# A grouped-query attention stage with two key/value heads side by side in the partition halves, in two groups of 16 units instead of four of 8

**Profiler page.** The page is one execution under the profiler, slowest core; times in us unless marked ns, Lnnn a source line. Parts: engine busy times, 40 slices in busy tenths (PEclk is TensorE's granted clock), DMA queues, the critical chain, the costliest instruction groups (busy, mean ns, idle before and its releaser), DMA issues.

```text
span 4105.7 us, 58595 instructions
## 1 busy us (share of the span) xinstructions
PE 3914.7 (95%) x20636; PEld 3301.4 (80%) x20636; DVE 1970.6 (48%) x3203; ACT 1489.8 (36%) x2438; POOL 1744.0 (42%) x2117
## 2 busy tenths in 40 slices
PE   7999999999989989999999999999989999999998
PEld 6887899999877768887777788788867777887887
DVE  5566552333456663335647623622466475225225
ACT  3222221111245532223646633322255465333223
POOL 2122133333321026665642354566646423545665
PEclk9999999999989999999999999999999999999999
DMA  4444211121110013222121122222211211322222
GB/s 175 153 140 138 90 57 62 62 66 61 52 36 21 16 44 103 97 97 88 42 77 57 57 98 91 74 98 97 92 62 42 77 55 64 103 87 77 95 96 98
DMA packets 92843, 328.30 MB, mean 80 GB/s; under 512 B 10336, under 2 KB 12640, under 8 KB 92640
## 3 DMA queue, kind: packets, MB, share of 16 engines
q1 hardware_dynamic: 91024, 323.61, 23.9%
q10 hardware_dynamic: 1616, 1.90, 0.2%
HBM read 323.38 MB, written 2.10 MB: 79 GB/s over the span
## 4 chain that ended last, share of the span: by engine, by line
issue 44%; PE 28%; POOL 23%; DVE 4%; ACT 1%; POOLq 0%; DMA 0%; DVEq 0%; SPq 0%; ACTq 0%
POOL Wl L277 22%; PE psum L1255 9%; PE psum L1256 8%; PE psum L1257 8%; PE psum L1417 1%; PE psum L1295 1%; POOL stage L313 0%; DVE hand L2202 0%; DVE S L2202 0%; POOLq L284 0%; DVE Ph L2211 0%; PE psum L1459 0%; DVE Pl L2451 0%; DVE Ql L3221 0%; PE psum L1312 0%
## 5 line engine op out<-in xcount | busy, mean ns | idle before, releaser
L277 POOL TENSOR_TENSOR Wl<-raw,Wh 128x256 fp32r<-128x256 f32 x2040 | 1625.7, 828 | 2312.2 <-ACT Wh L439 2312.2
L439 ACT ACTIVATE Wh<-raw 128x1024 fp32r<-128x1024 f32 x510 | 540.0, 1059 | 1594.2 <-PE psum L1257 1570.8
L1255 PE MATMUL psum<-Hh,Wh 128*128 128x512 f32 (+1 forms) x2704 | 1029.2, 381 | 42.2 <-DVEq L2245 13.4
L1256 PE MATMUL psum<-Hl,Wh 128*128 128x512 f32 (+1 forms) x2704 | 1011.2, 374 | 0.0
L1257 PE MATMUL psum<-Hh,Wl 128*128 128x512 f32 (+1 forms) x2704 | 1010.2, 374 | 0.0
L1255 PE MATMUL psum<-Gh,Wh 128*128 128x512 f32 (+3 forms) x2032 | 748.5, 368 | 12.4 <-DVE Gl L2935 4.5
L1257 PE MATMUL psum<-Gh,Wl 128*128 128x512 f32 (+3 forms) x2032 | 743.5, 366 | 0.0
L1256 PE MATMUL psum<-Gl,Wh 128*128 128x512 f32 (+3 forms) x2032 | 743.3, 366 | 0.0
L1255 PEld LDWEIGHTS psum<-Hh,Wh 128*128 128x128 f32 x2704 | 515.3, 191 | 145.5 <-issue 48.1
L1257 PEld LDWEIGHTS psum<-Hh,Wl 128*128 128x128 f32 x2704 | 514.6, 190 | 71.2
L1256 PEld LDWEIGHTS psum<-Hl,Wh 128*128 128x128 f32 x2704 | 515.2, 191 | 67.6 <-issue 1.3
(11 more groups left out here) (366 smaller groups left out, 4538.1 us busy)
## 6 DMA issues: line engine op xcount, KB each, us to landing
raw<-in_wstream SPq DMA_DIRECT2D x510, 512.0 KB, 3.4
stage<-in_ada SPq DMA_DIRECT2D x80, 512.0 KB, 4.4
M<-in_ada SPq DMA_DIRECT2D x16, 512.0 KB, 6.4
X<-in_xT SPq DMA_DIRECT2D x4, 512.0 KB, 9.2
out<-X SPq DMA_DIRECT2D x8, 256.0 KB, 2.0
X<-in_ctxT SPq DMA_DIRECT2D x4, 256.0 KB, 8.7
M<-in_memT ACTq DMA_DIRECT2D x1, 1024.0 KB, 5.3
M<-in_axial ACTq DMA_DIRECT2D x1, 512.0 KB, 3.4
```

The source lines that it names most:

```text
L277: pool.tensor_tensor(Wl[:, s, c], raw[:, s, c], Wh[:, s, c].bitcast(F32), ALU.subtract).then_inc(v["w_low"], 1)
L439: act.activation(Wh[:, s], raw[:, s], ACT.Copy).then_inc(v["w_high"], 1)
L1255: pe.matmul(dst, a[0], b[0], start=first, stop=False)
L1256: pe.matmul(dst, a[0], b[1], start=False, stop=False)
```

**Timings so far.**

- median of 3: 4108.6 us (4106.99 to 4111.36)
- profiled execution, span: 4105.7 us
- PE matmul busy: 3914.7 us, 95%
- PE weight load busy: 3301.4 us, 80%
- DVE busy: 1970.6 us, 48%
- POOL busy: 1744.0 us, 42%
- ACT busy: 1489.8 us, 36%
- weight blocks loaded: 510 of 512 KB, 3.4 us each

**Computes.**

```python
def gqa_attend(q, k, v):
    bsz, nq, _, _ = q.shape
    qg = q.reshape(bsz, nq, KV_HEADS, ATT_HEADS // KV_HEADS, HEAD_DIM)
    s = jnp.einsum('bqhgd,bkhd->bhgqk', qg, k).astype(jnp.float32) * HEAD_DIM ** -0.5
    p = jax.nn.softmax(s, axis=-1).astype(v.dtype)
    o = jnp.einsum('bhgqk,bkhd->bqhgd', p, v)
    return o.reshape(bsz, nq, ATT_HEADS * HEAD_DIM)
...
    def kv(p):
        k, v = jnp.split(p, 2, axis=-1)
        return rms_norm(heads(k, KV_HEADS), k_g), heads(v, KV_HEADS)

    px = hx @ w_in
    qx = apply_axial_rope(rms_norm(heads(px[..., :nq], ATT_HEADS), q_g), cos, sin)
    kx, vx = kv(px[..., nq:])
    kx = apply_axial_rope(kx, cos, sin)
...
        kc, vc = kv(hc @ w_in[:, nq:])
    k_all = jnp.concatenate([kc, kx], axis=1)
    v_all = jnp.concatenate([vc, vx], axis=1)
```

**Change tried.** A group is now a pair of key/value heads, one in each row half, and there are two groups of 16 units; a query tile pairs a head of the one with a head of the other, by the order of the weight columns, and the rows of the output weights are ordered to match. The keys of two heads are one block of 128 columns, so that two key blocks are projected instead of four; the values, already one block for two heads, keep their two. The key and value blocks that are projected beside units go in two halves, one a unit. The spreading of the key roots takes twelve 128-column matmuls of a broadcast column with the identity instead of two 384-column matmuls of a diagonal that DVE built. A table says which work stands beside which unit.

```diff
@@ -802,8 +802,22 @@
     q_raw, q_sq = ([M[:, (t + j) * SEQ:(t + j + 1) * SEQ] for j in range(2)] for t in (2, 4))
     v_raw = M[:, 6 * SEQ:6 * SEQ + TOK]
     soft = v["ada_sum"][:, 0, :]
-    root_q = [[soft[:, 20 + 16 * p + 8 * t:28 + 16 * p + 8 * t] for t in range(2)] for p in range(2)]
-    return exps, k32, k2, q_raw, q_sq, v_raw, soft[:, 12:14], soft[:, 14:16], [soft[:, 68 + 2 * s:70 + 2 * s] for s in range(4)], soft[:, 52:66], root_q
+    root_q = [soft[:, 20 + 8 * t:28 + 8 * t] for t in range(4)]
+    return exps, k32, k2, q_raw, q_sq, v_raw, soft[:, 12:14], soft[:, 14:16], [soft[:, 72 + 2 * s:74 + 2 * s] for s in range(4)], soft[:, 52:72], root_q
+
+
+KEY_ROOTS = 12
+BESIDE_UNITS = (
+    {0: ("rotated", "keys 0"), 2: ("keys 1",), 4: ("queries",), 5: ("key sums",), 6: ("spread", "rotated", "values 0"), 7: ("rotated keys", "values 1"),
+     8: ("queries",), 9: ("sums",), 10: ("rotated",), 12: ("queries",), 13: ("sums",), 14: ("rotated",)},
+    {0: ("queries",), 1: ("turned values",), 2: ("sums", "rotated"), 4: ("queries",), 5: ("sums",), 6: ("rotated",),
+     8: ("queries",), 9: ("sums",), 10: ("rotated",)})
+
+
+def pair_of(p, u):
+
+    j = 8 * p + (u - 3) // 2
+    return j // 2, j % 2
 
 
...
@@ -1752,42 +1762,44 @@
             mm = mm3(dst, (Vh[:, kt, :], Vl[:, kt, :]), w, kt == 0, kt == 5)
         mm.then_inc(v["tile_done"], 1)
 
-    def keys():
+    def both_halves():
         project_block(H, ALL_SEGS)
 
     def queries():
         project_block(H, X_SEGS)
 
-    def square_sums(t):
+    def square_sums(t, n_raw, keys=False):
 
         b = tiles.take(pe)
-        pe.wait_ge(v["raw_done"], counts.raw_done.next(3 if t == 0 else 1))
+        pe.wait_ge(v["raw_done"], counts.raw_done.next(n_raw))
         at = 0
-        if t == 0:
-            for tt in range(6):
-                pe.matmul(psum[:, b, at:at + 1], k2[:, tt * P:(tt + 1) * P], bones[:, 0:1], start=True, stop=True)
-                at += 1
-        for qt in range(4):
-            mm = pe.matmul(psum[:, b, at:at + 2], q_sq[t][:, qt * P:(qt + 1) * P], bones[:, 0:P:64], start=True, stop=True)
-            at += 2
+        for square, n in (((k2, 6),) if keys else ()) + ((q_sq[t % 2], 4),):
+            for tt in range(n):
+                mm = pe.matmul(psum[:, b, at:at + 2], square[:, tt * P:(tt + 1) * P], bones[:, 0:P:64], start=True, stop=True)
+                at += 2
         mm.then_inc(v["tile_done"], 1)
 
     def spread_roots():
+
         pe.wait_ge(v["diag_ready"], counts.diag_ready.next())
-        flat = hand[:].rearrange("p s c -> p (s c)")
         for j in range(2):
-            exact(P, HALF, ones, flat[:, j * HALF:(j + 1) * HALF])
+            b = tiles.take(pe)
+            for i in range(3):
+                for h in range(2):
+                    root = roots[:, 2 * (3 * j + i) + h:2 * (3 * j + i) + h + 1]
+                    mm = pe.matmul(psum[64 * h:64 * h + 64, b, i * P:(i + 1) * P], root.broadcast_to([P, 64]), ident, start=True, stop=True)
+            mm.then_inc(v["tile_done"], 1)
 
     def rotated_keys():
         pe.wait_ge(v["keys_scaled"], keys_scaled.next())
         exact(P, SEQ, rot0, k32[:, X0:TOK])
 
     def rotated_queries(t):
-        exact(P, SEQ, rot0, q_raw[t])
-
-    def turned_values():
-
-        pe.wait_ge(v["raw_done"], counts.raw_done.next(2))
+        exact(P, SEQ, rot0, q_raw[t % 2])
+
+    def turned_values(n_raw):
+
+        pe.wait_ge(v["raw_done"], counts.raw_done.next(n_raw))
         for c, n in ((0, 4), (4, 2)):
             b = tiles.take(pe)
             for i in range(n):
@@ -1795,49 +1807,49 @@
             mm.then_inc(v["tile_done"], 1)
 
     project_first(ALL_SEGS, X_SEGS)
-    square_sums(0)
+    square_sums(0, 3, True)
     spread_roots()
     queries()
-    keys()
+    both_halves()
     rotated_keys()
     rotated_queries(0)
-    square_sums(1)
-    turned_values()
-    for g in range(4):
-        more = g < 3
-        for u in range(8):
-            scores(g, u)
-            if u % 2:
-                if u > 1:
-                    output((u - 3) // 2, u == 3 and g % 2 == 0)
-                elif g > 0:
-                    output(3, False)
-            if g or u:
+    square_sums(1, 1)
+    turned_values(2)
+    made, summed, rotated, raws = 2, 2, 1, 0
+    held = None
+    for p in range(2):
+        for u in range(16):
+            scores(p, u)
+            if u % 2 and (p or u > 1):
+                output((u - 3) // 2, u == 3)
+            if p or u:
                 turned_weights(u - 1)
-            if u == 0:
-                rotated_queries(1)
-                if more:
-                    keys()
-            if u == 1 and g == 2:
-                turned_values()
-            if more:
-                if u == 2:
+            for beside in BESIDE_UNITS[p].get(u, ()):
+                if beside == "queries":
                     queries()
-                if u == 3:
-                    square_sums(0)
-                if u == 4:
+                    raws += 1
+                elif beside in ("keys 0", "values 0"):
+                    held = arriving()
+                    project(held[0], slice(0, P), H, *ALL_SEGS[0], before=held[1])
+                    raws += 1
+                elif beside in ("keys 1", "values 1"):
+                    project(held[0], slice(0, P), H, *ALL_SEGS[1])
+                    raws += 1
+                elif beside in ("key sums", "sums"):
+                    square_sums(summed, raws, beside == "key sums")
+                    summed, raws = summed + 1, 0
+                elif beside == "spread":
                     spread_roots()
-                    queries()
-                if u == 5:
+                elif beside == "rotated keys":
                     rotated_keys()
-                if u == 6:
-                    rotated_queries(0)
-                    square_sums(1)
-                    if g == 1:
-                        keys()
+                elif beside == "turned values":
+                    turned_values(0)
+                else:
+                    rotated_queries(rotated)
+                    rotated += 1
     pe.wait_ge(v["exps_done"], counts.exps_done.next(2))
-    turned_weights(7)
-    output(3, False)
+    turned_weights(15)
+    output(7, False)
 
 
...
-    def inverse_roots(g, t):
+    def inverse_roots(t, keys=False):
 
         b = look()
         dve.wait_ge(v["roots_done"], counts.roots_done.next())
         free(b)
-        n = 14 if t == 0 else 8
+        n = KEY_ROOTS + 8 if keys else 8
         do(dve.reciprocal(roots[:, 0:n], roots[:, 0:n]))
-        ts(root_q[g % 2][t], roots[:, n - 8:n], 64 ** -0.5, ALU.mult)
-        if t == 0:
-            dve.tensor_tensor(diag, ident.unsqueeze(1).broadcast_to([P, 6, P]), roots[:, 0:6].unsqueeze(2).broadcast_to([P, 6, P]),
-                              ALU.mult).then_inc(v["diag_ready"], 1)
+        if keys:
+            dve.sem_inc(v["diag_ready"], 1)
+        ts(root_q[t % 4], roots[:, n - 8:n], 64 ** -0.5, ALU.mult)
...
         yield block(w["hyb_w_out"][0], m * P)
     yield from mlp(w["mlp_w1"][0], w["mlp_w2"][0])
     att = w["att_w_in"][0]
-    for g in range(4):
-        k = att[:, 1024 + 64 * g:1088 + 64 * g]
-        yield joined(k, k)
-        for t in range(2):
-            yield block(att, 256 * g + P * t)
-        if g % 2 == 0:
-            yield block(att, 1280 + 64 * g)
+
+    def query_pair(tile):
+        return [64 * (8 * (tile // 4) + 4 * a + tile % 4) for a in range(2)]
+
+    def queries(tile):
+        return joined(*(att[:, c:c + 64] for c in query_pair(tile)))
+
+    yield block(att, 1024)
+    yield queries(0)
+    yield queries(1)
+    yield block(att, 1280)
+    yield block(att, 1024 + P)
+    yield queries(2)
+    yield block(att, 1280 + P)
+    for t in range(3, KT):
+        yield queries(t)
+    rows = np.concatenate([np.arange(c, c + 64) for t in range(KT) for c in query_pair(t)])
     for m in range(KT):
-        yield block(w["att_w_out"][0], m * P)
+        yield block(w["att_w_out"][0], m * P, rows)
     yield from mlp(w["mlp_w1"][1], w["mlp_w2"][1])
```

More of the change, by code:

```diff
@@ L819, in attention_act, with exps @@
     scaled = Count()
-    def exps(g, u):
-        t, qt = u // 4, u % 4
+    def exps(p, u):
+        qt = u % 4
         for a in range(2):
@@ L841, in copied_sums, with high_output, half_keys, half_values @@
         tiles.skip()
-    def high_output(g, t, half):
+    def high_output(tile, half):
         act.wait_ge(v["outputs_scaled"], scaled.next())
-        act.activation(Gh[:, 2 * g + t, X0 + 256 * half:X0 + 256 * half + 256], v["S1"][:, 0:256], ACT.Copy).then_inc(v["high_done"], 1)
-    def keys():
[L850 to L855, removed]
+        act.activation(Gh[:, tile, X0 + 256 * half:X0 + 256 * half + 256], v["S1"][:, 0:256], ACT.Copy).then_inc(v["high_done"], 1)
+    def half_keys(j):
+        b = tiles.look(act)
+        c = slice(j * HALF, (j + 1) * HALF)
+        act.activation(k32[:, c], psum[:, b, 0:HALF], ACT.Copy)
```

(215 more changed lines are left out.)

9 lines of the change are left out of this document (2 added, 7 removed).

**Estimate beforehand.** TensorE was taken to set the time, in one fixed order. Removed work 27 us, plus 6 for square-sum waits, minus 6 for unfilled units, 3 for banks and 3 for clock, gave 21 us: 4087 us, range 4077 to 4099.

**After the run.** The edit saved 1.0% of the run time.

The changed kernel takes 4066.24 us (4064.76 to 4067.77) against 4109.98 us, a ratio of 0.9897 with a 95% interval of 0.9885 to 0.9909. The forecast was 4087 us with 4077 to 4099 as its range. The profiled execution spans 4064.3 us, 41.4 us less than that of before; matmul busy time falls by 31.7 us, to 3883.0 us.

A forecast was written before the change was run, and what follows sets the result against it.

The forecast's parts named there:

- the terms for the clock and for the waits: Clock: 3 us lost; waits: 6 us saved at square sums, 6 lost in unfilled units, 3 lost at the spreading unit.
- The removed work: TensorE work no longer done: key blocks 18 us, root spreading 3.7, square sums 3.0, key rotations 2.1; 27 us in sum.
- the smaller matmuls: Spreading in the loop 3.7 us less, one-column square sums 3.0 us less, two rotations of keys 2.1 us less.
- The value of 18: Two key blocks of 48 matmuls: 17 to 19 us, from 9.57 us between starts and 8.3 us at the higher rate.
- longer gaps would bring the lower clock: Longer TensorE gaps bring the lower clock for a few microseconds after each; 3 us taken off the gain.
- taking the square sums from behind the rotation would save 6 us of waits: Square sums waited 8.8 us in three behind a rotation; units of their own save perhaps 6 us.
- its next term: Units with only a rotation or nothing become about seven from four, waiting for exponentials; some 6 us come back.
- unfilled units would give 6 us back: About seven units with a rotation or nothing, each waiting 2 to 3 us for exponentials; some 6 us lost.
- the unit with the spreading: Unit holding spreading, a rotation and half of the values asks for seven banks and may wait 3 us.

**Why the prediction was wrong.**

The change made the kernel 43.7 us faster, 1.03% (interval 0.91 to 1.15%), where 21 us were forecast. The direction and the main mechanism were right: TensorE sets the time here, and work taken from it shortens the run. What failed were the terms for the clock and for the waits, which both had the wrong sign: together they were to cost 6 us and gave back about 14.

The main cause of the gain is TensorE work that is no longer there, about 26 us of the 40.2 us by which the loop of attention units (first scores to the scores of the last unit) shrank. The largest part of it is the projection of two key blocks. With 96 such matmuls put back into the changed kernel, where it projects keys and values in halves, and nothing else, it took 4087.24 us, 20.5 us more by the ratios, and its loop grew by 20.0 us: 16.7 us by the matmuls' own step and 3.3 us by the clock. The rest is key rotations, key sums and root spreading, done twice instead of four times: by the rows, 9.5 us less in the loop. No run puts these back alone.

Point by point:

- The removed work was put at 27 us (18 for the key blocks, 3.7, 3.0 and 2.1 for the smaller matmuls). The traces give 16.7 and 9.5, so 26 us. This step held. The value of 18 included some time at the lower clock; at the higher one it is 16.7.
- The step that failed first is the clock. It was said that longer gaps would bring the lower clock and cost 3 us. In the loop the time at the lower of TensorE's two levels (1.2 instead of 2.4 GHz) fell from 45.9 to 29.6 us, a gain of about 8 us: 11 us between forecast and measurement. The forecast counted only the gaps to be added and did not go on to ask how many gaps the old schedule had and what each cost behind it. There were twelve stretches at that level, of which nine start in or just behind a gap of TensorE (the first behind the one that ends where the loop begins) and three behind the key sums; after, there are seven, six by a gap and one behind the key sums. So two of the five that went stood behind key sums that the change took out: by the count 6.8 of the 16.3 us, in no term of the forecast either. With four gaps of 3.3 us filled by matmuls whose results nobody reads, the low stretches behind all four went and the units behind them ran in 7.5 to 8.2 us instead of 8.9 to 10.3 us. There the gaps brought the lower clock, not the number of matmuls.
- It was said that taking the square sums from behind the rotation would save 6 us of waits. Done alone in the kernel before, it gave 0.9994 (0.9984 to 1.0003). The wait of 2.9 us for a bank hid a wait for the exponentials behind it, and when the sums left, that one stood there with 3.3 us. A wait in a list is worth only what the next one behind it leaves over. In the change the 8.8 us of these waits went and the waits for the exponentials grew by 7.0: that the forecast's 6 and its next term nearly cancel is right, but the 6 are no saving of their own.
- It was said that unfilled units would give 6 us back. The waits for the exponentials in the loop's traces rose from 13.6 to 20.6 us, 7.0 us. This was right in size.
- Three us were taken off for the unit with the spreading, for want of banks. Its trace shows no wait. Two waits of 2.33 us for a bank, ahead of key blocks behind a rotation, left with the change and were in no term, and one of 2.0 us came. In all, the idle time of TensorE in the loop fell by 5.7 us, from 28.5 to 22.8, where the terms together had a growth of 3 us.

The sum is then 26 + 6 + 8 = 40 us in the loop, and the span ahead of it is 1.2 us shorter. The other 2.3 us of the 43.7 are within what runs differ by.

How work and gaps act together also matters. With seven eighths of two key blocks cut out of the kernel before, the time fell by 14.9 us, but the loop in its trace by 9.6 us only, where the matmuls alone are 14.6: in the old places the cut opened 2.4 us of gaps and 6.8 us at the lower clock. Joining the halves of the projections again in the changed kernel costs 3.6 us in the loop, so that the halves are a small part.

By the Trainium skill, "TensorE: Matmul & The Clock Gate", the part on the HAM clock gate, TensorE's clock has two states and its idleness brings the lower one. The trace agrees, with matmul steps of 0.43 us behind a gap of 3.3 us and 0.23 us where the gap is filled. The rule of thumb that this page of the Trainium skill gives under "HAM oscillation" warns only of gaps longer than any in the loop of either kernel; here gaps of 2.3 to 3.3 us are followed by the lower clock, and the measurement decides.

What stays open: in the kernel before three low stretches begin right behind the key sums with no gap ahead, and one in the kernel after. Adding six two-column matmuls to each of five units of the changed kernel lengthened the loop by 5.7 us and left 25.9 us at the lower clock, against 29.6 us, and two of the five sets were followed by a low stretch at once. So such a set can be followed by a low stretch, but adding sets did not raise the total. Why was not found, and since no run takes the key sums alone out of the kernel before, the shares of the missing key sums and the missing gaps in the 8 us are a count and not shown. Nor is it shown why the gaps shrank: ACT and DVE have 8 and 11 us less to do in the loop, for two blocks and two rounds of key work, and no run gives them that work back alone.

**What to carry to other kernels.**

Where TensorE works in a fixed order with few waits, work taken out of it can count at its own step, and rows give that well: 96 matmuls counted in full where no new gap opened, and a third of the time of 84 came back where gaps did. Then count the gaps, before and after: each of 2 to 3.3 us here could cost another 1.7 us or so behind it through the clock (or nothing), and by the four filled gaps, useful work moved into such a gap should be worth more than its own length. The bank wait in front of a small job was worth nothing here, since a wait for a longer chain stood right behind it; look for that second wait before you count the first.

**What the runs showed of the hardware that was not expected.**

- With 64 matmuls of no use added, the loop became shorter, 247.5 us instead of 251.7, since 13.9 us at the lower clock went away.
- Stretches at the lower clock are not independent. One that was prevented can come back behind a later gap: a gap of 2.7 us near the end of the loop had no low stretch behind it in the changed kernel, and had one when the gaps ahead were filled and it was 3.2 us long (its unit took 9.00 us instead of 7.46).
- The length of a gap does not decide it. Of the 24 gaps of 3.2 to 3.6 us in the loops of the eight kernels, 17 have a low stretch that begins in them or up to 2.3 us behind them. With the halves of the projections joined again, two gaps of 3.30 us had none.
- Of the 74 low stretches in these eight loops, those at their very end counted too, 59 begin in a gap of 1.9 us or more or up to 2.3 us behind one. The other 15 have no such gap near; they begin at the end of a set of some 20 records of matmuls one or two columns wide, or up to 1.6 us behind it.
